# Opening of a fused three-block kernel: smaller first transfers, an early table load, roundings ahead of squares, a shorter sum

## The chip, the cores and the metric

The kernel runs on one core of one Trainium2 chip. The metric is the device time of one execution in microseconds; the time before is the median of three runs. The engines are TensorE (PE; its weight loads are listed as PEld), VectorE (DVE), ScalarE (ACT), GpSimd (POOL) and SyncE (SP, which here issues all transfers).

## The reference

The program computes three transformer-like blocks one after the other on 256 tokens of width 2048, in float32: a block with a gated convolution, gated linear attention and memory attention; a block with sparse attention, a spatial gate and a feed-forward part; a block with latent attention and a two-way RWKV scan. Only the very beginning of the first block matters here:

```python
h = rmsnorm(x, ln_in_g)            # x * rsqrt(mean(x * x) + EPS) * g, per token
proj = h @ w_in                    # its first 2048 columns are conv_a
...
u = conv_a * sigmoid(conv_b)
```

So before anything else the kernel needs x, the gain vector `ln_in_g`, the sum of the squares of x over the 2048 channels of each token, and the first product, `conv_a`.

## The kernel before

Everything is held channel-major: a [128 x 16 x 256] tile is 16 chunks of 128 channels by 256 tokens. A weight matrix comes in *units* of 256 output columns (2 MB). A unit is loaded in two halves of 1 MB into a ring of four slots (`ring`, two units deep), and is used in four *quarters* of [128 x 1024], each of which covers four of the 16 chunks of the contraction.

Products are made from split operands. For each quarter ScalarE rounds the weights to the short format (`round_weights`, L273, into one of two buffers `w_hi`), VectorE forms the remainder in place (`rest_of_weights`, L279), and TensorE runs 8 *wide* matmuls with the rounded weights against x's rounded part and remainder side by side (L355, 512 columns) and 8 *narrow* ones with the weights' remainder against x's rounded part (L357, 256 columns). ScalarE's rounding of quarter n waits until TensorE has finished the wide matmuls of quarter n - 2, which used the same buffer. When a unit is done, ScalarE copies half of the result out (L500), VectorE adds the other half (L512) and, in the first product, multiplies by the norm's factor per token (L641); only then does the counter `bank_free` rise, for which TensorE waits before it starts the unit after the next.

There is no planner; each engine has its own program written out by hand, and semaphores tie them together. The first product (`first_product`, with `Opening`) is special. It does not wait for the norm: it multiplies x * gain, and the norm's factor comes in at L641. The order at the start is this.

- SP (`Opening.sp`) issues all 900 columns of small vectors (`vecs`), then x in four quarters of 512 KB with the first unit's two halves in between, the constants `ones` and `ident`, and the second unit's halves. `prefetch` then loads later halves as their slots come free.
- ScalarE (`Opening.act`) waits for `vecs` and for each quarter of x, rounds its four chunks with the gain as scale (L1127), rounds the weights of quarters 0 and 1, then squares all of x in four pieces (L1132), and only then goes on with quarters 2 and 3 (`lead.act_part`). In `act_part(u, part)` parts 0 and 1 are quarters 2 and 3 of unit u; parts 2 and 3 are quarters 0 and 1 of unit u + 1, with the epilogue behind part 3.
- VectorE (`Opening.dve`) forms x's remainders (L1146) a quarter at a time, with the weights' remainders of quarters 0 and 1 in between; the others follow.
- TensorE does unit 0's four quarters (it waits for x's remainder of that quarter, and for the weights), then `add_up`: 16 matmuls of a matrix of ones with the squares (L1138), each of which the trace shows as two records, then units 1 to 7.
- The sum goes to VectorE (mean, L1067), ScalarE (root, L838), VectorE (reciprocal, L1070), and then into unit 0's scaling (L641) and the normed x for the products that follow (L990).

The later blocks also enter through `first_product`, without an opening.

## Time and profile before

| | |
|---|---|
| runs, us | 3771.24, 3774.16, 3775.93; median 3774.16 |
| profiled execution: span from first to last instruction | 3771.6 us |
| the runs beside that span | -0.4 to +4.3 us |
| PE, PEld, DVE, ACT busy in the span | 97%, 89%, 70%, 50% |
| mean granted TensorE clock | 0.994 |
| first matmul | 10.21 us |
| first matmul of unit 1, of unit 2 | 35.20 us, 46.74 us |

The profiled execution's own time stands on the page only as its span; the timed runs lie around it. A timeline row gives the start, the time from its first start to its last end, the engine, the line, the operation, the tiles written and read, the shape and the number of instructions merged; in brackets stands how long the engine was idle ahead of it and what ended that. Merged instructions overlap by about a tenth of a microsecond at their ends, so the distance between two starts is the better measure of what one costs.

### The profile page before, as it was taken

How to read it: one execution, taken by the hardware profiler on the slowest of the kernel's cores; microseconds unless marked ns; L12 is line 12 of the kernel's file. 1: busy time of each engine (PE TensorE's matmuls, PEld its weight loads, DVE VectorE, ACT ScalarE, POOL GpSimd, SP SyncE). 2: the span in 40 equal slices, each digit the busy share in tenths (PEclk: the TensorE clock that was granted, in tenths of full speed). 3: DMA queues.
4: the chain of work that ended last, by engine and by line, in shares of the span. 5: the costliest groups of instructions: out<-in, count | busy, mean ns of one | idle time of the engine just before them, and what ended most of it. 6: DMA issues, size and time to landing. Idle time of an engine off the chain costs nothing.

```text
span 3771.6 us, 74853 instructions
## 1 busy us (share of the span) xinstructions
PE 3673.4 (97%) x30266; PEld 3356.2 (89%) x30266; DVE 2649.0 (70%) x3864; ACT 1885.8 (50%) x2466; POOL 0.2 (0%) x4
## 2 busy tenths in 40 slices
PE   8999999999999999999999999999999999999997
PEld 7999988999898889899988888888889988899896
DVE  6799877887755775667676666565775878776565
ACT  5444444435555554467455544444544545455653
POOL 0000000000000000000000000000000000000000
PEclk9999999999999999999999999999999999999998
DMA  5555544434554555644555555555556512134453
GB/s 200 175 184 179 180 152 161 168 114 169 210 179 165 195 181 200 221 148 178 184 179 185 188 189 188 183 188 188 190 179 211 168 59 63 56 129 158 153 201 134
DMA packets 99110, 634.90 MB, mean 168 GB/s; under 512 B 10864, under 2 KB 14320, under 8 KB 28720
## 3 DMA queue, kind: packets, MB, share of 16 engines
q1 hardware_dynamic: 98832, 631.00, 49.0%
q8 instruction: 199, 3.26, 0.3%
q14 instruction: 79, 0.65, 0.0%
HBM read 622.53 MB, written 8.42 MB: 167 GB/s over the span
## 4 chain that ended last, share of the span: by engine, by line
PE 87%; DVE 8%; ACT 2%; issue 2%; DMA 1%; SPq 0%; DVEq 0%; ACTq 0%
PE ps_gemm L355 34%; PE ps_gemm L344 18%; PE ps_gemm L357 17%; PE ps_gemm L341 6%; DVE ring_r L279 2%; DVE arena L1384 1%; ACT w_hi L273 1%; DVE arena L1681 1%; PE ps_gemm L2068 1%; PE ps_gemm L2134 1%; PE ps_aux L2134 1%; PE ps_aux L2068 1%; PE ps_aux L1794 1%; PE ps_aux L1239 1%; PE ps_aux L2226 0%
## 5 line engine op out<-in xcount | busy, mean ns | idle before, releaser
L279 DVE TENSOR_TENSOR ring_r<-ring,w_hi 128x1024 fp32r<-128x1024 f32 (+3 forms) x1260 | 1411.5, 1125 | 875.8 <-ACT w_hi L273 860.7
L273 ACT ACTIVATE w_hi<-ring 128x1024 fp32r<-128x1024 f32 (+3 forms) x1260 | 1226.8, 979 | 1246.4 <-PE ps_gemm L355 701.3
L355 PE MATMUL ps_gemm<-arena_r,w_hi 128*128 128x512 f32 x5824 | 1470.7, 395 | 21.6 <-ACT w_hi L273 11.4
L355 PEld LDWEIGHTS ps_gemm<-arena_r,w_hi 128*128 128x128 f32 x5824 | 1051.5, 189 | 215.4 <-issue 21.0
L357 PEld LDWEIGHTS ps_gemm<-arena_r,ring_r 128*128 128x128 f32 x5824 | 795.1, 191 | 70.7 <-DVE ring_r L279 14.1
L357 PE MATMUL ps_gemm<-arena_r,ring_r 128*128 128x256 f32 x5824 | 814.2, 283 | 9.8 <-DVE ring_r L279 9.6
L344 PE MATMUL ps_gemm<-arena_r,w_hi 128*128 128x256 f32 (+2 forms) x4896 | 660.5, 285 | 8.3 <-ACT w_hi L273 7.4
L344 PEld LDWEIGHTS ps_gemm<-arena_r,w_hi 128*128 128x128 f32 (+2 forms) x4896 | 615.8, 190 | 13.8 <-ACT w_hi L273 7.7
L344 PE MATMUL ps_gemm<-arena_r,ring_r 128*128 128x256 f32 (+3 forms) x2448 | 364.9, 285 | 13.7 <-DVE ring_r L279 13.6
L344 PEld LDWEIGHTS ps_gemm<-arena_r,ring_r 128*128 128x128 f32 (+3 forms) x2448 | 321.2, 190 | 21.8 <-DVE ring_r L279 20.1
L1384 DVE SCALAR_TENSOR_TENSOR arena<-arena,vecs (+15 forms) x480 | 191.8, 460 | 0.0
L341 PE MATMUL ps_gemm<-w_hi,arena_r 128*128 128x256 f32 x1344 | 179.2, 285 | 0.0
L341 PEld LDWEIGHTS ps_gemm<-w_hi,arena_r 128*128 128x128 f32 x1344 | 168.5, 192 | 0.6 <-issue 0.2
L500 ACT ACTIVATE act_tmp<-ps_gemm 128x512 f32<-128x512 f32 x182 | 106.9, 587 | 9.1 <-PE ps_gemm L357 8.7
L512 DVE TENSOR_TENSOR dve_tmp<-ps_gemm,act_tmp 128x512 f32<-128x512 f32 x154 | 105.2, 683 | 4.3 <-ACT act_tmp L500 4.2
L2233 ACT ACTIVATE arena<-ps_gemm 128x512 f32<-128x512 f32 (+3 forms) x72 | 46.4, 644 | 103.1 <-PE ps_gemm L2134 69.4
L341 PE MATMUL ps_gemm<-ring_r,arena_r 128*128 128x256 f32 x672 | 96.4, 283 | 0.9 <-DVE ring_r L279 0.9
L341 PEld LDWEIGHTS ps_gemm<-ring_r,arena_r 128*128 128x128 f32 x672 | 87.5, 192 | 1.1 <-DVE ring_r L279 1.1
L533 ACT ACTIVATE arena_r<-arena 128x512 fp32r<-128x512 f32 (+1 forms) x66 | 41.4, 627 | 53.6 <-DVE arena L662 23.6
L608 ACT ACTIVATE act_tmp<-dve_tmp 128x512 f32<-128x512 f32 x50 | 31.6, 632 | 69.1 <-DVE dve_tmp L512 69.1
L581 ACT ACTIVATE arena<-ps_gemm 128x512 f32 (+2 forms) x46 | 27.4, 595 | 75.2 <-PE ps_gemm L341 45.7
L2277 DVE TENSOR_TENSOR arena<-arena,eye 128x256 f32<-128x256 f32 x80 | 33.3, 424 | 31.5 <-ACT arena L2233 30.8
(370 smaller groups left out, 2617.2 us busy)
## 6 DMA issues: line engine op xcount, KB each, us to landing
ring<-in_ff SPq DMA_DIRECT2D x128, 1024.0 KB, 4.9
ring<-in_w_out SPq DMA_DIRECT2D x48, 1024.0 KB, 5.0
ring<-in_gate SPq DMA_DIRECT2D x32, 1024.0 KB, 4.9
ring<-in_conv_a SPq DMA_DIRECT2D x16, 1024.0 KB, 5.0
ring<-in_conv_b SPq DMA_DIRECT2D x16, 1024.0 KB, 4.9
ring<-in_gla_v SPq DMA_DIRECT2D x16, 1024.0 KB, 4.9
ring<-in_conv_z SPq DMA_DIRECT2D x16, 1024.0 KB, 5.0
ring<-in_conv_out SPq DMA_DIRECT2D x16, 1024.0 KB, 5.0
```

The source lines that it names most:

```text
L273: nc.scalar.activation(w_hi[q % 2][:, 0:size], ring[slot][:, part], ACT.Copy).then_inc(hi_ready, 1)
L279: nc.vector.tensor_tensor(ring_lo[slot][:, part], ring[slot][:, part], w_hi[q % 2][:, 0:size].bitcast(F32), ALU.subtract).then_inc(lo_read ...
L341: mm = nc.tensor.matmul(bank[:, 0:cols], r[:, kk, c * P:(c + 1) * P], w[:, k * cols:(k + 1) * cols], start=start, stop=stop)
L344: mm = nc.tensor.matmul(bank[0:cw, 0:T], w[:, k * cols + c * cw:k * cols + (c + 1) * cw], r[:, kk, :], start=start, stop=stop)
L355: mm = nc.tensor.matmul(halves, w, r_both[:, :, kk, :], start=q == 0 and k == 0, stop=False)
L357: mm = nc.tensor.matmul(halves[:, rest_half, :], w, r_hi[:, kk, :], start=False, stop=q == 3 and k == kc // 4 - 1)
L500: nc.scalar.activation(tmp[slot][:, :, :], second, ACT.Copy, scale=s.scale if s.kind == "copy" else 1.0).then_inc(half_copied, 1)
L512: nc.vector.tensor_tensor(tmp2[slot][:, :, :], first, tmp[slot][:, :, :], ALU.add).then_inc(totalled, 1)
L1384: x = nc.vector.scalar_tensor_tensor(out=ch(CV, cc, lag, T), in0=ch(U, cc, 0, T - lag), scalar=w, in1=ch(CV, cc, lag, T), op0=ALU.mult, op ...
L2068: x = nc.tensor.matmul(out_banks[c], whi[:, k * 256 + c * P:k * 256 + (c + 1) * P], H[m][:, 4 * q + k, :], start=q == 0 and k == 0 and m = ...
L2134: return lambda R: mm(q.XY[crossed(R, c), c % 2, out:out + CH], lhs[R, c, :], rhs[R, c, :], start=True, stop=True)
L2233: cp = lambda o, i: nc.scalar.activation(o, i, ACT.Copy)
```

## The change

Transfers: the 16 gain columns come first by themselves, the first weight half is cut into two quarters, each behind a quarter of x; the other vectors come last. ScalarE runs a small activation on the gain columns before x is there. VectorE starts on x's remainders after two of four chunks. ScalarE and VectorE round all four quarters of unit 0 in step with x; the squares lie behind them, between the roundings of unit 1. VectorE adds the 16 chunks of squares pairwise to 4 (`dve_fold`), and TensorE's sum has 4 matmuls instead of 16 and stands between quarters 1 and 2 of unit 1.

```diff
--- before.py
+++ after.py
@@ -1017,16 +1017,24 @@
                 def _(act):
                     if opening:
                         opening.act(act)
-                    lead.act_part(act, 0, 0)
-                    lead.act_part(act, 0, 1)
-                    lead.act_part(act, 0, 2)
-                    lead.act_part(act, 0, 3)
+                        opening.act_square(0)
+                        opening.act_square(1)
+                        lead.act_part(act, 0, 2)
+                        opening.act_square(2)
+                        lead.act_part(act, 0, 3)
+                        opening.act_square(3)
+                        act.wait_ge(opening.vecs_in, opening.vecs_parts)
+                        lead.act_part(act, 1, 0)
+                        lead.act_part(act, 1, 1)
+                    else:
+                        lead.act_unit(act, 0)
                     root(act, b_in + 1, outer)
                     if mid:
                         root(act, b_in + 2, inner)
                     for u in range(1, lead.n):
-                        lead.act_part(act, u, 0)
-                        lead.act_part(act, u, 1)
+                        if u > 1 or not opening:
+                            lead.act_part(act, u, 0)
+                            lead.act_part(act, u, 1)
                         if 1 < u < 6:
                             act.wait_ge(split_in, parts.made0 + u - 1)
                             nc.scalar.activation(parts.hi(u - 2), parts.raw(u - 2), ACT.Copy).then_inc(split_hi, 1)
@@ -1041,9 +1049,11 @@
                         lead.pe_quarter(pe, 0, q)
                         if q == 1 and not opening:
                             sums.add_up(pe)
-                    if opening:
-                        opening.add_up(pe)
-                    for u in range(1, lead.n):
+                    for q in range(4):
+                        lead.pe_quarter(pe, 1, q)
+                        if q == 1 and opening:
+                            opening.add_up(pe)
+                    for u in range(2, lead.n):
                         lead.pe_unit(pe, u)
                     for p in run.prods:
                         p.pe(pe)
@@ -1054,10 +1064,17 @@
                     link = chain_linker(dve)
                     if opening:
                         opening.dve(dve)
-                    lead.dve_part(dve, 0, 0)
-                    lead.dve_part(dve, 0, 1)
+                        opening.dve_fold(dve, 0)
+                    else:
+                        lead.dve_part(dve, 0, 0)
+                        lead.dve_part(dve, 0, 1)
                     lead.dve_part(dve, 0, 2)
                     rest_of_weights(dve, 0, lead.g0 + 1, 1)
+                    if opening:
+                        opening.dve_fold(dve, 1)
+                        opening.dve_fold(dve, 2)
+                        dve.wait_ge(opening.vecs_in, opening.vecs_parts)
+                        lead.dve_part(dve, 1, 0)
                     dve.wait_ge(sums_done, b_sums + (1 if opening else 0))
                     if mid:
                         link(v.tensor_scalar(inner, psa[:, 0, 0:T], 1.0 / D, EPS, ALU.mult, ALU.add))
@@ -1065,7 +1082,7 @@
                         v.scalar_tensor_tensor(out=outer, in0=psa[:, 1, 0:T], scalar=1.0 / D, in1=stat[:, 2, :], op0=ALU.mult, op1=ALU.add).then_inc(root_in, 2)
                     else:
                         v.tensor_scalar(outer, psa[:, 0, 0:T], 1.0 / D, EPS, ALU.mult, ALU.add).then_inc(root_in, 1)
-                    lead.dve_part(dve, 1, 0)
+                    lead.dve_part(dve, 1, 1 if opening else 0)
                     dve.wait_ge(root_done, b_root + 1)
                     link(v.reciprocal(outer, outer))
                     lead.dve_epilogue(dve, 0, 0)
@@ -1074,7 +1091,8 @@
                             lead.dve_part(dve, u, 0)
                         if u < 5:
                             parts.make(dve, u - 1).then_inc(split_in, 1)
-                        lead.dve_part(dve, u, 1)
+                        if u > 1 or not opening:
+                            lead.dve_part(dve, u, 1)
                         if mid and u == 3:
                             dve.wait_ge(root_done, b_root + 2)
                             link(v.reciprocal(inner, inner))
@@ -1102,51 +1120,78 @@
             def __init__(s, x, squares, split, gain):
                 s.x, s.squares, s.split, s.gain = x, squares, split, gain
                 s.x_in = stage_sems(*[f"x_in{q}" for q in range(4)])
-                s.vecs_in, s.consts = stage_sems("vecs_in", "consts_in")
+                s.vecs_parts = 32 if VEC_AT[gain] else 16
+                s.gain_in, s.first_in, s.vecs_in, s.consts, s.hi_half, s.folds = stage_sems("gain_in", "first_quarter_in", "vecs_in", "consts_in", "hi_half", "folds")
                 st.splits += 4
                 st.split_by["last"] = (st.splits, 4)
                 norm_base[0] += 4
 
             def sp(s, sp):
-                sp.dma_start(vecs[:, :], ins["vecs"]).then_inc(s.vecs_in, 16)
-                for q in range(4):
-                    sp.dma_start(s.x[:, 4 * q:4 * q + 4, :], ins["x_t"][:, 4 * q:4 * q + 4, :]).then_inc(s.x_in[q], 16)
-                    if q < 2:
-                        load_half(sp, 0, q)
+                name, _, kc, cols = units[0]
+                n = kc * cols // 4
+                first = ins[name][bass.ds(0, 1)].rearrange("a p n -> (a p) n")
+                at = VEC_AT[s.gain]
+                sp.dma_start(vecs[:, at:at + DC], ins["vecs"][:, at:at + DC]).then_inc(s.gain_in, 16)
+                sp.dma_start(s.x[:, 0:4, :], ins["x_t"][:, 0:4, :]).then_inc(s.x_in[0], 16)
+                sp.dma_start(ring[0][:, 0:n], first[:, 0:n]).then_inc(s.first_in, 16)
+                sp.dma_start(s.x[:, 4:8, :], ins["x_t"][:, 4:8, :]).then_inc(s.x_in[1], 16)
+                sp.dma_start(ring[0][:, n:2 * n], first[:, n:2 * n]).then_inc(w_ready[0], 16)
+                sp.dma_start(s.x[:, 8:12, :], ins["x_t"][:, 8:12, :]).then_inc(s.x_in[2], 16)
+                load_half(sp, 0, 1)
+                sp.dma_start(s.x[:, 12:16, :], ins["x_t"][:, 12:16, :]).then_inc(s.x_in[3], 16)
+                for h in range(2):
+                    load_half(sp, 1, h)
                 sp.dma_start(ones[:, :], ins["ones"]).then_inc(s.consts, 16)
                 sp.dma_start(ident[:, :], ins["ident"]).then_inc(s.consts, 16)
-                for h in range(2):
-                    load_half(sp, 1, h)
+                end = at + DC
+                if at:
+                    sp.dma_start(vecs[:, 0:at], ins["vecs"][:, 0:at]).then_inc(s.vecs_in, 16)
+                sp.dma_start(vecs[:, end:NVEC], ins["vecs"][:, end:NVEC]).then_inc(s.vecs_in, 16)
+
+            def act_square(s, q):
+                nc.scalar.activation(s.squares[:, 4 * q:4 * q + 4, :], s.x[:, 4 * q:4 * q + 4, :], ACT.Square).then_inc(sq_ready, 1)
 
             def act(s, act):
                 act.sem_inc(bank_free, 2)
-                act.wait_ge(s.vecs_in, 16)
+                act.wait_ge(s.gain_in, 16)
+                nc.scalar.activation(tmp[0][:, 0, 0:DC], vecs[:, VEC_AT[s.gain]:VEC_AT[s.gain] + DC], ACT.Identity)
                 for q in range(4):
                     act.wait_ge(s.x_in[q], 16)
                     for c in range(4 * q, 4 * q + 4):
                         x = nc.scalar.activation(s.split[0][:, c, :], s.x[:, c, :], ACT.Identity, scale=vcol(s.gain, c))
+                        if c % 4 == 1:
+                            x.then_inc(s.hi_half, 1)
                     x.then_inc(split_hi, 1)
-                    if q < 2:
+                    if q == 0:
+                        act.wait_ge(s.first_in, 16)
+                        nc.scalar.activation(w_hi[0][:, :], ring[0][:, 0:DC * T // 4], ACT.Copy).then_inc(hi_ready, 1)
+                    else:
                         round_weights(act, 0, 0, q)
-                for q in range(4):
-                    nc.scalar.activation(s.squares[:, 4 * q:4 * q + 4, :], s.x[:, 4 * q:4 * q + 4, :], ACT.Square).then_inc(sq_ready, 1)
 
             def add_up(s, pe):
                 pe.wait_ge(s.consts, 32)
-                pe.wait_ge(sq_ready, 4)
-                for c in range(DC):
-                    mm = nc.tensor.matmul(psa[:, 0, 0:T], ones[:, :], s.squares[:, c, :], start=c == 0, stop=c == DC - 1)
+                pe.wait_ge(s.folds, 3)
+                for c in range(4):
+                    mm = nc.tensor.matmul(psa[:, 0, 0:T], ones[:, :], s.squares[:, c, :], start=c == 0, stop=c == 3)
                 mm.then_inc(sums_done, 1)
 
+            def dve_fold(s, dve, n):
+                if n < 2:
+                    dve.wait_ge(sq_ready, 2 * n + 2)
+                else:
+                    dve.wait_ge(s.folds, 2)
+                a, b = ((0, 4), (8, 12), (0, 8))[n]
+                nc.vector.tensor_tensor(s.squares[:, a:a + 4, :], s.squares[:, a:a + 4, :], s.squares[:, b:b + 4, :], ALU.add).then_inc(s.folds, 1)
+
             def dve(s, dve):
-                dve.wait_ge(s.vecs_in, 16)
+                dve.wait_ge(s.gain_in, 16)
                 for q in range(4):
-                    dve.wait_ge(split_hi, q + 1)
                     for c in range(4 * q, 4 * q + 4):
+                        if c % 2 == 0:
+                            dve.wait_ge(*((s.hi_half, q + 1) if c % 4 == 0 else (split_hi, q + 1)))
                         x = nc.vector.scalar_tensor_tensor(out=s.split[1][:, c, :], in0=s.x[:, c, :], scalar=vcol(s.gain, c), in1=s.split[0][:, c, :].bitcast(F32), op0=ALU.mult, op1=ALU.subtract)
                     x.then_inc(split_done, 1)
-                    if q < 2:
-                        rest_of_weights(dve, 0, 0, q)
+                    rest_of_weights(dve, 0, 0, q)
 
         def last_norm(src, gain, dst, add=None, add_in=None):
 
```

## Rows read from the trace of the kernel before

**Rows 1.** The page: busy time of the engines; the chain of waits by engine.
```profile
PE 3673.4 (97%) x30266; PEld 3356.2 (89%) x30266; DVE 2649.0 (70%) x3864; ACT 1885.8 (50%) x2466; POOL 0.2 (0%) x4
...
PE 87%; DVE 8%; ACT 2%; issue 2%; DMA 1%; SPq 0%; DVEq 0%; ACTq 0%
```

**Rows 2.** Stretches of 5 us: busy by engine (instructions), clock, DMA share, GB/s.
```profile
5.00:10.00 5.00, 0.00 (x0) 0.00 (x0) 1.57 (x4) 4.67 (x8) 0.00 (x0) 1.00 1.01 415
...
20.00:25.00 5.00, 3.73 (x11) 3.02 (x12) 2.36 (x2) 2.07 (x3) 0.00 (x0) 0.66 0.44 179
```

**Rows 3.** Timeline of TensorE, from unit 0 to the start of unit 2.
```profile
10.21 3.75 PE L355 MATMUL ps_gemm<-arena_r,w_hi 128*128 128x512 f32 x8 [10.21 <-DVE arena_r L1146]
...
15.07 2.00 PE L355 MATMUL ps_gemm<-arena_r,w_hi 128*128 128x512 f32 x8
...
21.27 3.65 PE L355 MATMUL ps_gemm<-arena_r,w_hi 128*128 128x512 f32 x8 [3.24 <-ACT w_hi L273]
...
25.69 2.00 PE L355 MATMUL ps_gemm<-arena_r,w_hi 128*128 128x512 f32 x8
...
28.48 7.07 PE L1138 MATMUL ps_aux<-arena,ones 128*128 128x256 f32 x32
...
35.20 2.19 PE L355 MATMUL ps_gemm<-arena_r,w_hi 128*128 128x512 f32 x8
...
38.19 2.00 PE L355 MATMUL ps_gemm<-arena_r,w_hi 128*128 128x512 f32 x8
...
46.74 2.00 PE L355 MATMUL ps_gemm<-arena_r,w_hi 128*128 128x512 f32 x8
```

**Rows 4.** Timeline of ScalarE in the opening.
```profile
5.32 1.28 ACT L1127 ACT_TABLE_LOAD   x1 [5.32 <-DMA arena<-in_x_t]
6.62 1.70 ACT L1127 ACTIVATE arena_r<-arena,vecs 128x256 fp32r<-128x256 f32 x4
8.22 1.04 ACT L273 ACTIVATE w_hi<-ring 128x1024 fp32r<-128x1024 f32 x1
...
13.08 3.31 ACT L1127 ACTIVATE arena_r<-arena,vecs 128x256 fp32r<-128x256 f32 x8 [1.16 <-DMA arena<-in_x_t]
16.30 3.88 ACT L1132 ACTIVATE arena<-arena 128x1024 f32<-128x1024 f32 x4
```

**Rows 5.** Timeline of VectorE in the opening.
```profile
8.43 1.67 DVE L1146 SCALAR_TENSOR_TENSOR arena_r<-arena,vecs,arena_r 128x256 fp32r<-128x256 f32 x4 [8.43 <-ACT arena_r L1127]
10.02 1.22 DVE L279 TENSOR_TENSOR ring_r<-ring,w_hi 128x1024 fp32r<-128x1024 f32 x1
11.16 1.66 DVE L1146 SCALAR_TENSOR_TENSOR arena_r<-arena,vecs,arena_r 128x256 fp32r<-128x256 f32 x4
...
35.59 0.42 DVE L1067 TENSOR_SCALAR stat<-ps_aux 128x256 f32<-128x256 f32 x1 [5.49 <-PE ps_aux L1138]
...
39.72 1.75 DVE L1070 RECIPROCAL stat<-stat 128x256 f32<-128x256 f32 x1
...
42.22 0.69 DVE L641 SCALAR_TENSOR_TENSOR arena<-dve_tmp,stat 128x512 f32<-128x512 f32 x1
```

**Rows 6.** One stretch of 1 us: TensorE busy, granted clock, DMA share, GB/s.
```profile
22.00:23.00 1.00, 1.00 (x3) 0.50 0.41 172
```

**Rows 7.** First pieces of the chain of waits: start, us, what.
```profile
0.74 0.40 SPq L1111
...
1.19 4.06 DMA arena<-in_x_t
```

**Rows 8.** First transfer: size, us from issue to landing.
```profile
vecs<-in_vecs SPq DMA_DIRECT2D x1, 450.0 KB, 3.2
```

**Rows 9.** Two later stretches of 50 us, columns as in rows 2.
```profile
150.00:200.00 50.00, 48.16 (x380) 46.02 (x379) 49.46 (x98) 23.03 (x25) 0.00 (x0) 1.00 0.49 168
...
3000.00:3050.00 50.00, 43.98 (x881) 40.73 (x880) 36.48 (x79) 25.20 (x41) 0.00 (x0) 0.90 0.31 102
```

**Rows 10.** VectorE's costliest group up to 120 us: busy, mean ns, idle before.
```profile
L279 DVE TENSOR_TENSOR ring_r<-ring,w_hi 128x1024 fp32r<-128x1024 f32 x36 | 43.9, 1224 | 32.5 <-ACT w_hi L273 32.5
```

## The prediction

> **What bounds the kernel now.** I read the page's busy shares and its chain of waits first. TensorE is busy 97% of the span and carries 87% of the chain [rows 1]: the kernel is one long stream of matmuls, and a change pays only where it takes away time in which that stream stands still, runs at half pace, or does work nobody needs. The stretches of 5 us at the start show where that is [rows 2]: TensorE does nothing in the first 10 us and is busy 3.73 of the 5 us before 25. So I took the timeline engine by engine, up to the first matmul of unit 2 (46.74), the first point that both kernels reach with the same work done. All that the diff touches lies ahead of it.
>
> Four pieces of those 46.74 us can move. (a) The first matmul starts at 10.21 [rows 3]. ScalarE waits for x until 5.32, then loads its table (1.28), then rounds x and the first weights; VectorE starts only when all four x chunks are rounded [rows 4, 5]. (b) Unit 0's quarter 2 starts at 21.27 after 3.24 us of idle, released by ScalarE, which did 3.88 us of squares ahead of that quarter's rounding [rows 3, 4]. (c) The same quarter runs at half pace: its eight wide matmuls take 3.65 us where later ones take 2.00, and the granted clock is 0.50 (1.2 GHz) there after that idle [rows 3, 6]. (d) Adding up the squares takes TensorE from 28.48 to 35.20 [rows 3].
>
> **The change part by part.**
> *(a) Start.* Before, x's first quarter is issued at 1.19 and lands 4.06 later, at 5.25 [rows 7], behind 450 KB of vecs, issued at 0.74. After, only 8 KB (16 columns) stand ahead of it. At the 415 GB/s of 5 to 10 us [rows 2], 450 KB are 1.1 us, so 4.2 is the lower end; vecs themselves took 3.2 from issue to landing [rows 8], which for x issued at 1.19 with 64 KB more gives 4.55; none of it gained is 5.3. I take 4.5, nearest to the vecs row. The gain columns, first in the queue, land between 0.74 + 3.2 - 1.1 = 2.8 and 3.9; then 1.28 of table load and the small warm-up (at most 0.4, one of the 128x256 roundings [rows 4]) put ScalarE free between 4.3 and 5.6, likely 4.4. So the x rounding starts at 4.5 instead of 6.62. From there ScalarE needs 1.60 for four chunks (6.62 to 8.22) and 1.05 for the weights [rows 4], to 7.15. VectorE, allowed in after two chunks, starts about 5.5 and does its four (1.6) inside that. The first matmul follows 0.1 later, at 7.3. Saved: 2.9 (bounds 1.8 to 3.2).
>
> The Trainium skill, ScalarE: Activation LUTs, section What ACT_TABLE_LOAD costs, says that a switch of sets costs 1.28 plus a drain of 1.38. In this trace the first ACTIVATE starts 0.02 after the load [rows 4], so there is no drain to hide here; by the page (a) would be some 1.4 larger and the sum 14.2.
>
> *(b) and (c) Quarters 1 to 3 without squares between.* Quarter 0 runs at its slow pace, as before: 10.21 to 15.07 is 4.86 [rows 3]; quarter 1 starts at 7.3 + 4.86 = 12.15, and at 2.79 a quarter (25.69 to 28.48 [rows 3]) quarter 2 wants to start at 14.95, quarter 3 at 17.75, unit 1 at 20.55. Are their inputs there? By bytes at the 415 GB/s rate and against x's third quarter, which landed at 13.08 [rows 4] with 4.1 MB up to it, the second weight half (3.7 MB) lands at 12.0 and x's last quarter (4.2 MB) at 13.2. ScalarE: quarter 1 done at 9.8; quarter 2's x 9.8 to 11.4, its weights 12.05 to 13.1; quarter 3's x 13.25 to 14.85, weights to 15.9. VectorE, at 1.60 + 1.14 a quarter (8.43, 10.02, 11.16 [rows 5]), ends quarter 2's remainder at 14.3 and quarter 3's at 17.2. Quarter 2's wide matmuls need 13.1, quarter 3's 16.0; the narrow ones, 1.9 us after the wide ones start, need 14.3 and 17.2. All are there by 0.6 us or more, so TensorE doesn't stop: the 3.24 go, and with the idle the half-pace stretch goes: 21.27 to 25.69 is 4.42 [rows 3], less 2.79 is 1.63. Bounds: 3.24 if the clock falls all the same, 4.87 if not; I take 4.87, for the stream has no gap of the kind that stood ahead of the 0.50 [rows 6].
>
> The squares cost ScalarE as much as before; they now lie behind quarter 3's rounding, at 15.9 to 17.8, 18.9 to 19.9 and 21.8 to 22.8, between roundings of unit 1, each of which has to wait for TensorE to be done with its buffer (from 17.1 on, every 2.79) anyway.
>
> *(d) Sum.* 32 matmul records become 8: 6.72 x 8/32 = 1.68, saved 5.04. New cost: three folds on VectorE. No row shows a 128x1024 add of plain f32; the nearest is the subtraction of the same shape, 1.22 [rows 5]; 0 to 1.5 each. They delay TensorE only if the last fold ends after unit 1's quarter 1 does, at 20.55 + 2 x 2.79 = 26.1. The last square ends at 22.8, so folds 1 and 2 run 22.9 to 24.1 and 24.2 to 25.4: 0.7 us of cover. At 1.5 each, 26.0: still covered.
>
> *Moved waits.* ScalarE and VectorE now wait for the rest of vecs, issued last. ScalarE reaches that wait at 22.8. By bytes (6.9 MB) it lands at 19.8, with ones and ident ahead of it. Behind the wait stand unit 1's last two roundings, but there are 3 us of cover. The sum, on TensorE at 26.1 to 27.8, ends before VectorE asks; then 0.42 + 1.15 (quarter 3's remainder) and reciprocal, total and scaling, 39.72 to 42.91 = 3.2 [rows 5], give the bank back at 33.0. Unit 2 needs that bank at 27.8 + 2.99 + 2.79 = 33.6 (2.99 is 35.20 to 38.19, the first quarter behind the sum [rows 3]): 0.6 us of cover. VectorE's remainder for unit 2's quarter 0 comes at 35.7, after making the first four chunks of the normed x (1.67, as four of the like [rows 5]), and TensorE's narrow matmuls stall some 0.2 to 0.3 there. I don't count it: it lies inside the bounds. SP gets two more issues of some 0.45 us; the queue is full of data meanwhile [rows 2], which hides them.
>
> *Sum:* 2.9 + 3.24 + 1.63 + 5.04 = 12.8 us. Unit 2 should start near 33.8. From there both kernels run the same instructions with TensorE as the pace, so the shift goes through to the end. Against the profile's span, 3771.6 - 12.8 = 3758.8. The median of the runs is 2.6 above that span, and the fastest below it, so I put the change on the median: 3774.2 - 12.8 = 3761.4.
>
> **The rivals.**
> *1. ScalarE and VectorE pace the opening.* The covers above are 0.6 to 0.7 us. If the rounding, subtraction and folds, now back to back with a handover each, run 0.5 us a quarter later, unit 0 loses some 1.5, the last fold another 1 and the bank another 0.5; the gain is 9.5 and the time 3764.7. For it: VectorE has 2.74 of work per 2.79 quarter. Against: each handover in the rows is only about 0.1 [rows 3 to 5].
> *2. The smaller transfers run slower.* Counting bytes back from the 13.08, the queue starts in effect at 3.1. Quarter 3's rounding is in time if x's last quarter lands by 15.0, which needs 4.2 MB at 353 GB/s; at 280 it lands at 18.1, quarter 3 starts at 20.85 instead of 17.75, the first x 0.6 later, and the gain is 9.1: 3765.1. Against: 415 GB/s at a DMA share of 1.01 while 512 KB and 1 MB pieces stand mixed in the queue [rows 2]. The Trainium skill, DMA: Bandwidth & Descriptors, section Measured, says to batch transfers to 1 MiB or more for 75% of peak; by its figure at 1 MB (341 GB/s) (a) would lose 0.25 and quarter 3 another 0.15, a sum of 12.4. In this trace the rate of the mixed queue is above it.
> *3. The gain is absorbed.* VectorE bounds the stretch from 150 us (49.46 of 50 busy [rows 9]). Were it to arrive there no earlier, nothing is left: 3774. Against: in the first 120 us it waits 32.5 us for roundings, which TensorE paces [rows 10], so it shifts along. A weaker form: in a later stage with pauses the granted clock is 0.90 over 50 us [rows 9], a fifth of it at half pace, worth 5 us; whether it falls there may turn on where the pause now lies. I allow 2.5 us either way.
> *4. Slower: the wait for vecs holds unit 1.* Its last half can be rounded only once all 6.9 MB are in. Before, that half starts at 38.19 + 2.79 = 40.98 [rows 3], and the rounding takes 1.15 with its handover, so the change loses when vecs lands after 39.8, that is below 6.9 MB / 36.7 us = 188 GB/s, less than half the rate in [rows 2]. At 150 GB/s it lands at 49.1, unit 1's half starts 9.3 later than before, and the time is 3783.5. Nothing in the trace runs that slowly with the queue full.
>
> **How the numbers follow.** A difference under 0.2% (7.5 us) can't be told from none here. Forecast, gain 11 to 14.5: 0.66. Rivals 1 and 2 together, gain 7.5 to 11: 0.20. Absorbed, within 7.5: 0.11. Slower: 0.03. So faster 0.86, same 0.11, slower 0.03. The bounds of (a) to (c) give gains of 10.1 to 13.1; the late clock adds 2.5 either way, and the median of three wanders by 1 to 2. Reaching towards rival 1 and a part of rival 3, the range is 3757 to 3767.5.
>
> **What would show it.** (a) The first activation near 4.5 with the table load ending before it, first matmul near 7.3. (b, c) No idle on TensorE between quarters 0 and 3, granted clock 1.00 throughout, unit 1 near 20.6. (d) Eight records of the sum matmul, 1.7 us, with no wait for the folds. Unit 2 near 33.8. It is wrong if TensorE waits for ScalarE's roundings or VectorE's folds by more than 1 us, or if unit 2 starts 13 us earlier and the end doesn't.

## The result and the profile after

The changed kernel takes 3767.8 us (median of 16 runs, 3762.3 to 3773.6) where the kernel before takes 3774.8 beside it (16 runs). The ratio is 0.9981, 95% interval 0.9974 to 0.9988: 7 us faster, between 4.5 and 9.8, where 12.8 were forecast. The time lies 0.3 us above the top of the range, and the gain just inside the 7.5 us that the prediction counted as no difference.

The page's shares hardly move, with 24 matmul records fewer than in [rows 1]:

```profile
PE 3667.4 (97%) x30242; PEld 3351.2 (89%) x30242; DVE 2653.7 (70%) x3867; ACT 1887.3 (50%) x2467; POOL 0.2 (0%) x4
...
PE 87%; DVE 9%; issue 2%; ACT 1%; DMA 1%; SPq 0%; DVEq 0%; ACTq 0%
```

**The opening gained nearly what was forecast.** The timeline of TensorE, against [rows 3]:

```profile
7.75 3.75 PE L355 MATMUL ps_gemm<-arena_r,w_hi 128*128 128x512 f32 x8 [7.75 <-DVE arena_r L1192]
...
13.01 2.36 PE L355 MATMUL ps_gemm<-arena_r,w_hi 128*128 128x512 f32 x8
...
16.16 2.00 PE L355 MATMUL ps_gemm<-arena_r,w_hi 128*128 128x512 f32 x8
...
21.75 2.00 PE L355 MATMUL ps_gemm<-arena_r,w_hi 128*128 128x512 f32 x8
...
27.33 1.89 PE L1175 MATMUL ps_aux<-arena,ones 128*128 128x256 f32 x8
28.87 2.19 PE L355 MATMUL ps_gemm<-arena_r,w_hi 128*128 128x512 f32 x8
...
34.65 2.00 PE L355 MATMUL ps_gemm<-arena_r,w_hi 128*128 128x512 f32 x8
```

No bracket stands behind any row after the first: once started, TensorE waits for nobody up to unit 2. Unit 2 starts at 34.65 where it started at 46.74, 12.1 us earlier. The stretch from 20 to 25 us, 3.73 busy at a clock of 0.66 before [rows 2], is full at full clock:

```profile
20.00:25.00 5.00, 5.00 (x31) 4.42 (x30) 3.81 (x5) 4.24 (x5) 0.00 (x0) 1.00 0.83 304
```

**Then the shift is lost.** I matched the matmuls of the two traces one by one (all but the sum's) and took the difference of their starts:

| same matmul, start before / after (us) | before minus after (us) |
|---|---|
| first of unit 2: 46.74 / 34.65 | 12.1 |
| 407.91 / 394.23 | 13.7 |
| 1170.95 / 1159.71 | 11.2 |
| 1348.03 / 1341.27 | 6.8 |
| 2468.86 / 2462.11 | 6.8 |
| 3072.06 / 3061.81, in the scan | 10.3 |
| 3312.26 / 3310.10, end of the scan | 2.2 |
| last: 3753.70 / 3749.49 | 4.2 |

There are two kinds of steps. At 516, 615 and 1246 us of the changed kernel, and at 3022 and 3046 of the kernel before, the granted clock falls to half for 3.4 or 6.8 us each; that takes 7 us of the shift away and, less the pauses that begin in the same stretch, gives 3.5 back. The window of 200 us over the first two, and the one of 100 over the last two (columns as in [rows 2]), in the kernel before:

```profile
500.00:700.00 200.00, 191.10 (x1083) 165.06 (x1081) 140.10 (x173) 93.62 (x108) 0.00 (x0) 1.00 0.46 158
...
3000.00:3100.00 100.00, 90.92 (x2274) 83.31 (x2273) 75.05 (x176) 49.63 (x83) 0.00 (x0) 0.95 0.26 84
```

and in the changed kernel:

```profile
500.00:700.00 200.00, 191.75 (x1093) 165.97 (x1092) 144.35 (x184) 93.43 (x108) 0.00 (x0) 0.98 0.46 159
...
3000.00:3100.00 100.00, 90.14 (x2469) 82.31 (x2471) 77.46 (x186) 47.56 (x78) 0.00 (x0) 1.00 0.22 72
```

The falls add up to about the same in both executions (mean clock 0.994 in both). The other loss, 8 us from 3072 to 3312, lies in the scan, the stage of many 64x64 products, whose code the change doesn't touch. TensorE's waits from 3000 to 3320 (line waited at, what for: us in total, times, longest), those for nothing that the profile shows, in the kernel before:

```profile
PE ps_gemm L2127 <- issue: 6.6, 7, 1.7
PE ps_gemm L2156 <- issue: 3.4, 2, 3.1
PE ps_gemm L2147 <- issue: 2.2, 4, 1.2
PE ps_aux L2156 <- issue: 1.0, 3, 0.4
```

and in the changed kernel, whose lines are 45 further down here:

```profile
PE ps_aux L2188 <- issue: 6.5, 4, 1.8
PE ps_gemm L2172 <- issue: 4.5, 4, 1.5
PE ps_aux L2172 <- issue: 4.0, 4, 1.1
PE ps_aux L2192 <- issue: 3.8, 2, 2.0
PE ps_aux L2201 <- issue: 2.5, 1, 2.5
```

13.2 us have become 21.3, 8.1 more. The two 8s are not the same sum: from 3072 to 3312 these waits account for 6.0 of the loss (8.8 us before, 14.8 after); some 2 us of their growth lie ahead of 3072, and inside the stretch the changed kernel has a further fall of the clock to half, 3.4 us from 3168, which is worth an estimated 1.7. "Issue" means that no engine, semaphore or transfer of the kernel's own holds TensorE back. Counting TensorE's records in order of start (weight loads, matmuls, waits), most of these pauses stand at records that are a multiple of 1024 apart, to within one or two (14 of 15 in the changed kernel, 11 of 16 before), the others 256 further on, and on the same record numbers (about 40757, 41781, ...) in both kernels. The code has moved against them: the sum has 24 matmul records fewer and as many weight loads fewer, so every later instruction stands 48 places earlier.

One such place from close by, in the changed kernel's timeline: TensorE is idle for 1.75 us in the middle of two interleaved groups of products.

```profile
3164.13 0.25 PE L2188 MATMUL ps_aux<-arena 64*64 64x64 f32 x2
3166.13 0.27 PE L2192 MATMUL ps_aux<-ident,arena 64*64 64x64 f32 x2 [1.75 <-issue]
```

The DMA view of 3163.8 to 3165.0 shows the one transfer of that time, a packet of the instruction queue:

```profile
DMA packets 1, 0.02 MB, mean 14 GB/s; under 512 B 0, under 2 KB 0, under 8 KB 0
...
q8 instruction: 1, 0.02, 5.3%
```

It starts at 3163.84, and TensorE goes on 2.29 later. That is so at all 25 of the places on the 1024 grid in the two traces: TensorE resumes 2.2 to 2.7 us after a 16 KB packet of that queue has begun (2.2 to 3.0 at the pauses of all the runs below). How long it pauses goes with how much work it still had by then. The place of the same record number in the kernel before had 2.1 us of work left and paused hardly at all:

```profile
3172.34 0.50 PE L2147 MATMUL ps_gemm<-ident,arena 64*64 64x64 f32 x4
3172.58 0.27 PE L2143 MATMUL ps_gemm<-arena 64*64 64x64 f32 x1
```

In the scan one such packet comes per 256 records, some 5 us. The Trainium skill, Runtime: NRT & Kernel Launch, section Instruction fetch mechanics, says that an engine's program is fetched in blocks of 16 KiB, 256 instructions, while it runs, and that crossing a block's end is "mostly hidden". Away from the scan the traces of both kernels agree: TensorE's waits from 100 to 2990 us and from 3325 to 3700 have no row for "issue". In the scan they don't: 12 to 28 us in the runs here.

### The profile page after: what moved, and what is told of

It reads as the page before. It is cut to its first block, busy times and chain, and to the rows that moved or that the text cites. A ratio compares the mean times of both kernels' runs of the same rounds, so it can differ in the third digit from the quotient of the medians.

```text
span 3767.3 us, 74812 instructions
## 1 busy us (share of the span) xinstructions
PE 3667.4 (97%) x30242; PEld 3351.2 (89%) x30242; DVE 2653.7 (70%) x3867; ACT 1887.3 (50%) x2467; POOL 0.2 (0%) x4
## 4 chain that ended last, share of the span: by engine, by line
PE 87%; DVE 9%; issue 2%; ACT 1%; DMA 1%; SPq 0%; DVEq 0%; ACTq 0%
PE ps_gemm L355 34%; PE ps_gemm L344 18%; PE ps_gemm L357 17%; PE ps_gemm L341 6%; DVE ring_r L279 2%; DVE arena L1429 1%; ACT w_hi L273 1%; DVE arena L1726 1%; PE ps_aux L2179 1%; PE ps_gemm L2113 1%; PE ps_aux L1839 1%; PE ps_gemm L2179 1%; PE ps_aux L1284 1%; DVE arena L2312 1%; PE ps_aux L2271 0%
## 5 line engine op out<-in xcount | busy, mean ns | idle before, releaser
L357 PEld LDWEIGHTS ps_gemm<-arena_r,ring_r 128*128 128x128 f32 x5824 | 797.0, 191 | 70.6 <-DVE ring_r L279 13.8
L344 PEld LDWEIGHTS ps_gemm<-arena_r,w_hi 128*128 128x128 f32 (+2 forms) x4896 | 614.9, 190 | 13.2 <-ACT w_hi L273 7.2
L344 PE MATMUL ps_gemm<-arena_r,ring_r 128*128 128x256 f32 (+3 forms) x2448 | 364.1, 285 | 12.5 <-DVE ring_r L279 12.2
L2278 ACT ACTIVATE arena<-ps_aux 128x512 f32<-128x512 f32 (+2 forms) x72 | 44.7, 621 | 37.0 <-PE ps_aux L2179 15.2
```

What stands on the lines that cost most here:

```text
L344: mm = nc.tensor.matmul(bank[0:cw, 0:T], w[:, k * cols + c * cw:k * cols + (c + 1) * cw], r[:, kk, :], start=start, stop=stop)
L357: mm = nc.tensor.matmul(halves[:, rest_half, :], w, r_hi[:, kk, :], start=False, stop=q == 3 and k == kc // 4 - 1)
L2278: cp = lambda o, i: nc.scalar.activation(o, i, ACT.Copy)
```

## The experiments

Theory A: the place of the scan's code against these block ends sets how long TensorE pauses, and the shorter sum moved it. Theory B: the granted clock falls at other moments. Theory C: the opening gives its gain back by itself.

**Restore the place of the code** (`after_pad48`): waits that are already satisfied, at the head of TensorE's program. The trace shows two such waits as one record, so 96 of them are 48 instructions.

```
 def _(pe):
+    if opening:
+        for _ in range(96):
+            pe.wait_ge(opening.x_in[0], 16)
     for q in range(4):
         lead.pe_quarter(pe, 0, q)
```

> The changed kernel, with 96 waits on a semaphore that is already full put at the head of TensorE's program, where it has nothing to do before its first operand; they are 48 instructions, as many as the shorter sum took away, so everything behind stands where it stood in TensorE's program before the change. Theory A (TensorE stalls at every 1024th instruction of its program, and the change moved the code against these places): the stalls at records 40757 to 55093 sum to some 12 us as before the change, in place of 22, and the time falls from 3767.8 by some 10 to about 3758. Theory B (the granted clock fell at other moments): 3767.8 within 2, the stalls still 22. Theory C (the opening itself gives back its gain): 3767.8 within 2.

Measured: 3765.5 us, ratio to before 0.9969 (0.9958 to 0.9980). The pauses are 12.5 us. The waits begin only when x is there, so the first matmul came at 10.51, unit 2 at 37.37: the opening loses 2.7 of its gain. The median is 2.3 us under the changed kernel's all the same, but the two intervals overlap (0.9974 to 0.9988 there). The expected 3758 had left out that delay. The pauses are as A has them; the time points away from C, which has no reason for a gain here, and doesn't decide by itself.

**Move the code and leave the opening** (`before_sum4`): only the first 4 of 16 chunks in the sum of the kernel before; the result lacks the other 12.

```
-for c in range(DC):
-    mm = nc.tensor.matmul(..., start=c == 0, stop=c == DC - 1)
+for c in range(4):
+    mm = nc.tensor.matmul(..., start=c == 0, stop=c == 3)
```

> The kernel before, whose sum of squares takes only the first 4 of the 16 chunks: the other 12 are left out of the result. TensorE's program is 48 instructions shorter, as in the changed kernel, and nothing else of the opening changes. Theory A: the opening gains the 5.0 us of twelve products at half pace, the stalls of the scan rise from 12 to some 22 us, so the time is 3774.8 - 5 + 10 = about 3780, slower than before although work is left out. Theories B and C: 3774.8 - 5 = about 3770.

Measured: 3775.4 us, ratio 0.9995 (0.9986 to 1.0004). Unit 2 starts 4.2 us earlier, and nothing of it arrives at the end. TensorE's waits in the scan:

```profile
PE ps_aux L2143 <- issue: 6.6, 4, 1.8
PE ps_gemm L2127 <- issue: 4.8, 4, 1.5
PE ps_aux L2127 <- issue: 3.8, 4, 1.2
PE ps_aux L2147 <- issue: 3.3, 2, 2.0
PE ps_aux L2156 <- issue: 2.5, 1, 2.5
```

These are the changed kernel's rows nearly one for one, 45 lines higher up, in the kernel before: 21.0 us. So the pauses came with the missing 48 instructions and not with the new opening. The time doesn't bear out A: it lies between A's 3780 and the others' 3770, and its distance from the kernel before, -5.3 to +1.5 us, holds the 5 less of B and C and not the 5 more of A. What the rows show is where the pauses come from; what they cost is left to the runs that follow.

**Take the folds out** (`after_sum16`): the whole sum at its new place, no folds.

```
-pe.wait_ge(s.folds, 3)
-for c in range(4):
+pe.wait_ge(sq_ready, 4)
+for c in range(DC):
...
-opening.dve_fold(dve, 0)
-opening.dve_fold(dve, 1)
-opening.dve_fold(dve, 2)
```

> The changed kernel with the sum over all 16 chunks of squares at its new place and no folds on VectorE: TensorE's program has its old length again. Theory A: the sum costs 5.5 us more (16 chunks by the rate of the four, 1.54 us), the scan's stalls fall from 22 to 12 us: 3767.8 + 5.5 - 10 = about 3763, faster than the changed kernel although it does more. Theories B and C: 3767.8 + 5.5 = about 3773.

Measured: 3771.2 us, ratio 0.9984 (0.9974 to 0.9994), 6 us under before: as much as the changed kernel, with the sum at its old price and unit 2 at 39.30, 4.7 later than changed. The pauses are 15.1. That the two kernels tie says that the fold's gain in the opening is about what the scan takes back. The time itself, 3771, is nearer to B and C's 3773 than to A's 3763; measured beside the kernel before, which took 3777.0 in that comparison, the gain of 6 us (2.3 to 9.8) lies between the 1.8 of B and C (3774.8 less 3773) and the 11.8 of A, and its interval holds neither.

**A third place** (`after_pad176`): 352 waits in the place of 96.

> The changed kernel with 352 such waits at the head of TensorE's program, 176 instructions: a third place of the code against the 1024. Theory A: the stalls of the scan take a third sum, neither 22 nor 12; in the trace of the changed kernel the stretch of instructions that would then stand ahead of the boundaries takes longer than the one that stands there now, so the estimate is 0 to 12 us, and the time 3748 to 3760. Theories B and C: 3767.8 within 2, or later by what the waits themselves take.

Measured: 3800.9 us, ratio 1.0064 (1.0049 to 1.0079). The waits end at 23.93, 54 ns each, and unit 2 starts 14.9 us later than in the changed kernel; in the scan the waits for VectorE rise from 6.9 to 15.2 us, and those for "issue" are:

```profile
PE ps_aux L2195 <- issue: 9.5, 6, 1.9
PE ps_aux L2182 <- issue: 7.7, 5, 2.0
PE ps_aux L2274 <- issue: 6.3, 4, 1.9
PE ps_gemm L2191 <- issue: 4.1, 3, 1.5
```

Their sum is 27.6 us: a third one, as A has it, on the wrong side. My estimate of 0 to 12 took the time that the instructions ahead of a boundary need; that is no measure of when the packet starts.

**Padding that costs nothing** (`after_early48`, `after_early24`): the waits look at a semaphore that ScalarE fills with its first instruction.

```
-pe.wait_ge(opening.x_in[0], 16)
+pe.wait_ge(bank_free, 2)
```

With them ran the changed kernel itself (`after_again`).

> The changed kernel once more, beside the others on one chip: 7 us under the kernel before, within 3; in the scan's window the stalls of TensorE that wait for nothing shown sum to 21 us.

> The changed kernel with the 48 instructions of padding again, but waiting on a semaphore that ScalarE fills with its first instruction, not on the first quarter of x. In the run with the padding behind x the 96 waits took the time from x's landing near 4.95 to 10.51 us, 58 ns each, and the first matmul was 2.8 us late; begun at about 1 us they end near 6.6, under the 7.75 of the first matmul. Theory A: the stalls of the scan about 13 us, the opening as in the changed kernel: some 8 us under the changed kernel, and 2.8 us under the kernel with the padding behind x. If the stalls make no difference: as the changed kernel.

> The same with 24 instructions of padding, half of the way between the changed kernel's place and that of the kernel before. Theory A: the stalls of the scan differ from both or lie between their 21 and 13 us, the time between 0 and 8 us under the changed kernel. If the stalls make no difference: as the changed kernel.

Measured, on one chip: changed 3768.4, ratio 0.9984 (0.9975 to 0.9993), pauses 23.0; 48 instructions 3760.1, ratio 0.9960 (0.9947 to 0.9974), pauses 11.9; 24 instructions 3760.0, ratio 0.9962 (0.9949 to 0.9976), pauses 16.1. With 48 the opening is the changed kernel's: first matmul at 8.03 (7.97 in that run of the changed one), unit 2 at 34.59 (34.18). The scan's pauses are back at the old sum:

```profile
PE ps_gemm L2175 <- issue: 4.2, 3, 1.6
PE ps_gemm L2195 <- issue: 3.2, 5, 1.5
PE ps_gemm L2204 <- issue: 3.2, 1, 3.2
PE ps_aux L2204 <- issue: 1.3, 3, 0.5
```

This decides it. Instructions that do nothing, in time in which TensorE idles anyway, bring 8.3 us by the medians; 8 were expected. The mean granted clock over the runs is 0.9946 for the changed kernel and for the 48, so no part of it shows in the clock. Both padded kernels beat the two kernels of this case, with intervals that end about where that of the changed kernel begins. That 24 and 48 instructions tie, at pauses of 16.1 and 11.9, five runs of each can't resolve.

**How the sum runs with the place** (`after_early36`, `after_early60`):

> The changed kernel with 36 instructions of early padding, between the 24 (stalls of the scan 16.4 us) and the 48 (12.1 us). Theory A: stalls of 12 to 16 us, so 7 to 9 us under the changed kernel. If the place of the code made no difference: as the changed kernel, 4 to 7 us under the kernel before.

> The changed kernel with 60 instructions of early padding: 120 waits of 58 ns from about 1 us end near 8.0 us, so the first matmul stays within 0.4 us. Theory A: by the step from 24 to 48 (4.3 us less in 24 instructions) the stalls fall on, to 10 us; by the 27.5 us at 176 they must rise again somewhere, so 10 to 18 us are open. Time 5 to 11 us under the changed kernel.

Measured: 36 instructions 3764.1, ratio 0.9967 (0.9955 to 0.9979), pauses 13.2; 60 instructions 3767.8, ratio 0.9976 (0.9967 to 0.9984), pauses 18.9. By the ratios, the first is 5 to 6 us under the changed kernel, for 7 to 9 expected, and the second 2 to 3, for 5 to 11: its pauses rose past the 18 that were left open. So the pauses run 21 to 23, 16, 13, 12, 19 us at 0, 24, 36, 48 and 60 instructions: a hollow around 40, which the kernel before happened to sit in.

**The same from the other side** (`before_early12`): 24 early waits in the kernel before.

> The kernel before with 24 early waits, 12 instructions, at the head of TensorE's program; they end near 2.4 us, long before its first product at 10.2, so nothing of the opening moves, and no other engine's program changes. TensorE's program now has the length of the changed kernel with 60 instructions of padding, whose stalls in the scan were 19.1 us. Theory A: the same 19 us here in place of 13.3, so 4 to 7 us slower than the kernel before. If the place of the code made no difference: the kernel before within 2 us.

Measured: 3779.1 against 3775.2, ratio 1.0005 (0.9996 to 1.0014), pauses 15.2. Too little to decide: the pauses rose by 2 us and not by 6, and this execution's opening was itself 2 us late (unit 2 at 48.73), which the edit doesn't explain. Equal program lengths do not give equal pauses, then: 18.9 and 15.2 here, and 11.9 to 15.1 in the four kernels of the old length (`before`, `after_pad48`, `after_early48`, `after_sum16`).

**The first transfer** (`after_vecs_whole`): the 450 KB of vectors first, as before the change; the two waits for the later part of them look at `gain_in` in its place.

```
-sp.dma_start(vecs[:, at:at + DC], ins["vecs"][:, at:at + DC]).then_inc(s.gain_in, 16)
+sp.dma_start(vecs[:, :], ins["vecs"]).then_inc(s.gain_in, 16)
...
-sp.dma_start(vecs[:, end:NVEC], ins["vecs"][:, end:NVEC]).then_inc(s.vecs_in, 16)
```

> The changed kernel with the vectors loaded whole and first again, as before the change (450 KB where now 8 KB stand), all else as changed; TensorE's program is the same. Theory 'the small first transfer sets the start': ScalarE's first rounding waits for the vectors and x, which then land at about 5.2 us as before the change, so the first matmul comes 0.3 us later (7.75 to 8.05) and the end with it. Rival 'the vectors cost what they weigh': 442 KB more ahead of x at the 415 GB/s of the busiest window are 1.1 us, first matmul near 8.8. In the scan no difference.

Measured: 3771.3 us, ratio 0.9993 (0.9984 to 1.0002), an interval that overlaps the changed kernel's beside it, so the timelines have to tell. That of ScalarE:

```profile
5.49 1.70 ACT L1157 ACTIVATE arena_r<-arena,vecs 128x256 fp32r<-128x256 f32 x4 [1.35 <-DMA arena<-in_x_t]
7.99 1.06 ACT L1163 ACTIVATE w_hi<-ring 128x1024 fp32r<-128x1024 f32 x1 [0.80 <-DMA ring<-in_conv_a]
```

and the first row of TensorE's, which now names the rounding of the weights:

```profile
9.19 3.75 PE L355 MATMUL ps_gemm<-arena_r,w_hi 128*128 128x512 f32 x8 [9.19 <-ACT w_hi L1163]
```

x is only 0.3 to 0.5 us later (5.17 and 4.95 in the two profiles of the changed kernel), but the first quarter of the weights, behind both, holds its rounding up by 0.80 more: 1.2 to 1.4 us at the first matmul, nearer to the rival's 1.1 than to 0.3. Of that 0.5 to 0.9 are left at unit 2 (35.10).

**The order of squares and roundings** (`after_squares_first`): in ScalarE's program the four squares go back ahead of the weights' third and fourth quarter.

```
...
-else:
+elif q == 1:
     round_weights(act, 0, 0, q)
+for q in range(4):
+    s.act_square(q)
```

> The changed kernel with ScalarE's four squares of 3.9 us put back ahead of the roundings of the third and fourth quarter of the first unit's weights; TensorE's program is the same. By the step of the prediction that gave the reordering 3.24 us of TensorE's idle time: unit 2 starts 3.2 us later than the 34.65 us, the end too. By the trace of the changed kernel: x's last rounding ends near 15.9, the squares at 19.8 and the third quarter's rounding at 20.8, where TensorE now begins with that quarter at 16.2: 4.6 us later. If the half pace of TensorE's first products covered it: no difference.

Measured: 3778.3 us, ratio 1.0001 (0.9991 to 1.0010): without this one move nothing is left of the change at the end (unit 2 is still 3.7 us earlier than before, and the scan's pauses are 23.1). The squares in ScalarE's timeline:

```profile
17.22 3.88 ACT L1150 ACTIVATE arena<-arena 128x1024 f32<-128x1024 f32 x4
21.00 1.99 ACT L273 ACTIVATE w_hi<-ring 128x1024 fp32r<-128x1024 f32 x2
```

and TensorE's behind them:

```profile
22.19 3.75 PE L355 MATMUL ps_gemm<-arena_r,w_hi 128*128 128x512 f32 x8 [5.48 <-ACT w_hi L273]
25.74 1.81 PE L357 MATMUL ps_gemm<-arena_r,ring_r 128*128 128x256 f32 x8
```

TensorE idles 5.48 us and then runs at half pace, 3.75 for what else takes 2.00; the granted clock is 0.50 (1.2 GHz) from 22 to 26. Unit 2 starts at 43.08, 8.4 us late: 0.9 at the first matmul, 5.2 more at the third quarter, 2.4 by the half pace. Both expected figures had left the half pace out.

**All runs in one table.** From each profile: what unit 2 gains on 46.74, less what the scan's pauses gained on 13.2; beside it the measured difference, (ratio - 1) x 3775.

| kernel | unit 2 | pauses | profile says | measured (95%) |
|---|---|---|---|---|
| changed | 34.65 | 21.3 | -4.0 | -7.2 (-9.8 to -4.5) |
| after_again | 34.18 | 23.0 | -2.8 | -6.0 (-9.4 to -2.6) |
| after_early24 | 33.79 | 16.1 | -10.0 | -14.3 (-19.3 to -9.1) |
| after_early36 | 34.56 | 13.2 | -12.2 | -12.5 (-17.0 to -7.9) |
| after_early48 | 34.59 | 11.9 | -13.5 | -15.1 (-20.0 to -9.8) |
| after_early60 | 35.08 | 18.9 | -6.0 | -9.1 (-12.5 to -6.0) |
| after_pad48 | 37.37 | 12.5 | -10.1 | -11.7 (-15.9 to -7.6) |
| after_pad176 | 49.55 | 27.6 | +17.2 | +24.2 (+18.5 to +29.8) |
| after_sum16 | 39.30 | 15.1 | -5.5 | -6.0 (-9.8 to -2.3) |
| after_vecs_whole | 35.10 | 19.5 | -5.3 | -2.6 (-6.0 to +0.8) |
| after_squares_first | 43.08 | 23.1 | +6.2 | +0.4 (-3.4 to +3.8) |
| before_sum4 | 42.49 | 21.0 | +3.6 | -1.9 (-5.3 to +1.5) |
| before_early12 | 48.73 | 15.2 | +4.0 | +1.9 (-1.5 to +5.3) |

Two numbers from one execution put the kernels nearly in the measured order; where they miss the interval, it is by 2.4 us at most. In 11 of the 13 rows the profile says less gain, or more loss, than was measured; all of them take 46.74 and 13.2 from the one profile of the kernel before. What is left is not settled. One part of it is the granted clock: in 89 runs of the kernel before that stood beside these kernels, those with a mean of 0.992 took 3781.9 us on average and those with 0.996 took 3770.6. Theory B is right that such falls move single runs by 10 us, but not that they took this gain: by run, the mean over the changed kernel's 16 was 0.9950, over those 89 of the kernel before 0.9941, and where both ran in one comparison (`after_again`) 0.9946 against 0.9943.

## Why the prediction was wrong

**The step that failed** is the one that closes the sum: "From there both kernels run the same instructions with TensorE as the pace, so the shift goes through to the end." The first half holds. The second doesn't follow: the same instructions at another place in TensorE's program are not equally fast. The pauses of the scan grew by 8.1 us in the profile (13.2 to 21.3), a term that the sum put at nothing, and with the place restored and the opening untouched (`after_early48`) the gain is 15.1, interval 9.8 to 20.0 (13.0 by the medians), which holds the forecast 12.8. The prediction had named this outcome as its refutation (unit 2 much earlier, the end not), without a cause for it. Rival 3 (absorbed) came nearest in size and had 0.11; its mechanisms were others. VectorE's bound swallowed nothing, as the shift stays 13.7 beyond its stretch, and the clock took 7 ahead of the scan, gave 3.5 back at its start and took an estimated 1.7 in it.

Step by step:

- *(a) Start*, 2.9 forecast, 2.46 measured. The table load came out earlier than I put it, ahead of the wait for the gain columns and not behind it; x came later, at 4.95 and not 4.5. ScalarE's timeline, against [rows 4]:

```profile
0.80 1.28 ACT L1157 ACT_TABLE_LOAD   x1 [0.80 <-PEq L3292]
2.53 0.22 ACT L1157 ACTIVATE act_tmp<-vecs 128x16 f32<-128x16 f32 x1 [0.44 <-DMA vecs<-in_vecs]
4.95 1.70 ACT L1161 ACTIVATE arena_r<-arena,vecs 128x256 fp32r<-128x256 f32 x4 [2.21 <-DMA arena<-in_x_t]
```

  Taking 450 KB away from ahead of x gained 0.3 for x, not the 0.75 that I took nor the 1.1 of the bytes. The larger part, by the rows, was the table load, 1.28 after x before [rows 4], now inside the wait. Most of the rest lies in the path from x's first rounding to the first matmul, 2.80 in place of 3.59, with VectorE let in after two chunks.
- *(b), (c) Idle and half pace*, 4.87 forecast. TensorE has no gap between quarters 0 and 3, and the clock is 1.00. Unit 1 started at 21.75 and not 20.55, because quarters 0 and 1 took 5.26 and 3.15, not 4.86 and 2.79: the slow pace of the start reached into quarter 1. In the second profile of the changed kernel they took 4.61 and 2.80, so that is scatter of the start.
- *(d) Sum*, 5.04 forecast, 5.18 measured (27.33 to 28.87 in place of 6.72). The bounds of 0 to 1.5 for a fold held the measured 1.23, and the cover was there. VectorE's timeline:

```profile
18.83 1.23 DVE L1184 TENSOR_TENSOR arena<-arena 128x1024 f32<-128x1024 f32 x1 [0.67 <-ACT arena L1152]
...
23.57 2.48 DVE L1184 TENSOR_TENSOR arena<-arena 128x1024 f32<-128x1024 f32 x2 [0.21 <-ACT arena L1152]
```

- *Moved waits.* The rest of the vectors landed 13.8 us after its issue, near 20.7, where I had 19.8; nobody waited for it, and rival 4 fell. Against [rows 8]:

```profile
vecs<-in_vecs SPq DMA_DIRECT2D x1, 442.0 KB, 13.8
vecs<-in_vecs SPq DMA_DIRECT2D x1, 8.0 KB, 1.8
```

- *The sum at unit 2*: 33.8 forecast, 34.65 and 34.18 measured, so 12.1 to 12.6 of the 12.8. Rivals 1 and 2, which were about this stretch, fell. (Rival 1's own terms, 1.5, 1 and 0.5, leave a gain of 9.8 and not its 9.5.)

What I could have seen before: the scan's "issue" waits, 13.2 us, stood in the trace of the kernel before. I had read the scan's row in [rows 9] for its clock alone, and left its waits unread because the diff doesn't touch that code.

## What to carry to other kernels

An edit that changes the number of instructions on the engine that sets the pace moves all code behind it, and where that code is dense in short instructions the move has a price of its own, of either sign; here it was as large as the gain looked for. Look for idle time with "issue" as its reason and count the records between two such pauses: equal distances point to the supply of instructions, and the packets of the instruction queue in the DMA view can confirm it. Padding in idle time is a cheap way to try other places, and a control for any measured gain of a few tenths of a per cent.

## What the runs showed that was not expected

- TensorE pauses in the scan while a 16 KB packet of instructions comes in, for up to 2.3 us, at the scan's start for up to 3.6; the sum over the stage went from 11.9 to 27.6 us with the place of the code. Why most of the pauses keep to every fourth packet, and what starts a packet, I could not tell from the records.
- A satisfied wait at the head of TensorE's program costs 54 to 58 ns (352 and 96 of them behind x's landing); two of them make one record.
- Idle time of TensorE costs more than itself: 5.48 us of waiting for ScalarE drew 2.4 us of half pace behind it, and the two together were worth the whole change.
